# The value products of a pair of query tiles moved to the head of the next slot of the weave

**Profile.** How to read it: one execution, slowest core, us unless ns; L and a number is a source line. 1 busy time by engine, 2 the same in 40 slices (tenths; PEclk the granted TensorE clock), 3 DMA queues, 4 the chain that set the end, 5 groups by cost and what they waited for, 6 DMA issues and landing times. The chain is left out here.

```text
span 3338.9 us, 47143 instructions
## 1 busy us (share of the span) xinstructions
PE 3056.3 (92%) x17166; PEld 2574.5 (77%) x17166; DVE 1936.1 (58%) x3481; ACT 1855.8 (56%) x3441; POOL 1105.3 (33%) x642
## 2 busy tenths in 40 slices
PE   8999999999688889999999888888888999889999
PEld 6877787877578878777778777767787777778998
DVE  3655646556366556666665666666656666653233
ACT  4444344342577756665665766666656666543443
POOL 0322314133245543322323222222232332224565
PEclk9999999999689989999999999999999999999999
DMA  6664646344645443332233332322133333333443
GB/s 203 183 199 145 197 142 198 124 122 143 192 140 180 148 136 111 112 114 90 86 107 98 105 113 83 106 86 91 62 120 123 133 109 108 101 100 108 133 139 117
DMA packets 316071, 426.65 MB, mean 128 GB/s; under 512 B 18289, under 2 KB 227202, under 8 KB 314818
## 3 DMA queue, kind: packets, MB, share of 16 engines
q1 hardware_dynamic: 315842, 423.64, 40.3%
HBM read 355.03 MB, written 68.55 MB: 127 GB/s over the span
## 5 line engine op out<-in xcount | busy, mean ns | idle before, releaser
L2009 POOL TENSOR_TENSOR st_ul<-st_ur,st_uh 128x1024 fp32r<-128x1024 f32 x180 | 428.8, 2404 | 868.7 <-ACT st_uh L1796 868.7
L2016 POOL TENSOR_TENSOR st_dl<-st_dr,st_dh 128x1024 fp32r<-128x1024 f32 x180 | 429.7, 2410 | 713.5 <-ACT st_dh L1806 713.5
L1980 DVE TENSOR_TENSOR st_ya<-st_ya,st_dp 128x512 f32<-128x512 f32 x544 | 366.9, 682 | 170.1 <-PE st_dp L1697 167.8
L1890 DVE TENSOR_TENSOR_SCAN st_g<-st_z,st_g,st_a 128x511 f32<-128x511 f32 (+2 forms) x336 | 369.8, 1101 | 0.8 <-issue 0.2
L1967 DVE TENSOR_TENSOR st_tl<-st_dp,st_th 128x512 fp32r<-128x512 f32 (+2 forms) x168 | 96.9, 577 | 470.5 <-ACT st_dp L1844 470.4
L1697 PE MATMUL st_dp<-st_dh,st_th 128*128 128x512 f32 x1020 | 337.6, 405 | 0.6 <-issue 0.6
L1697 PE MATMUL st_dp<-st_dh,st_tl 128*128 128x512 f32 x1020 | 337.9, 404 | 0.0
L1697 PE MATMUL st_dp<-st_dl,st_th 128*128 128x512 f32 x1020 | 337.3, 404 | 0.0
L536 PE MATMUL fr_pj<-fr_wl,fr_xh 128*128 128x512 f32 x816 | 332.1, 407 | 0.0
L536 PE MATMUL fr_pj<-fr_wh,fr_xh 128*128 128x512 f32 x816 | 325.8, 399 | 4.0 <-DVE fr_xl L846 4.0
L536 PE MATMUL fr_pj<-fr_wh,fr_xl 128*128 128x512 f32 x816 | 323.5, 396 | 0.0
(11 more groups left out here) (174 smaller groups left out, 6391.6 us busy)
## 6 DMA issues: line engine op xcount, KB each, us to landing
st_ur<-in_w_up SPq DMA_DIRECT2D x75, 1024.0 KB, 5.2
st_dr<-in_w_down SPq DMA_DIRECT2D x75, 1024.0 KB, 4.9
fr_wr<-in_w_in SPq DMA_DIRECT2D x96, 512.0 KB, 4.7
st_v<-v_split SPq DMA_DIRECT2D x72, 256.0 KB, 5.5
v_split<-fr_vs SPq DMA_DIRECT2D x21, 512.0 KB, 3.6
st_ur<-in_w_out SPq DMA_DIRECT2D x10, 1024.0 KB, 5.1
st_dr<-in_w_out SPq DMA_DIRECT2D x10, 1024.0 KB, 5.3
fr_xb<-in_x SPq DMA_DIRECT2D x17, 512.0 KB, 4.9
```

The source lines that it names most:

```text
L1890: ins = dve.tensor_tensor_scan(g[:, u % 2, n - 2::-1], z[:, u % 2, n - 1:0:-1], a[:, u % 2, n - 2::-1], g[:, u % 2, n - 1:n], ALU.add, ALU ...
L1980: dve.tensor_tensor(part, part, dp[:, k % BANKS], ALU.add).then_inc(s_fd, 1)
L2009: pool.tensor_tensor(ul[:, c], ur[:, c], raw(uh[:, c]), ALU.subtract).then_inc(s_ul, 1)
L2016: pool.tensor_tensor(dl[:, k], dr[:, k], raw(dh[:, k]), ALU.subtract).then_inc(s_dl, 1)
```

**Starting point.**

| what | value |
|---|---|
| median of 3 runs | 3337.21 us (3334.32 to 3338.84) |
| profiled execution, its own time | 3340.73 us |
| its span in the trace | 3338.9 us |
| TensorE busy (PE) | 3056.3 us, 92% |
| VectorE busy (DVE) | 1936.1 us, 58% |
| ScalarE busy (ACT) | 1855.8 us, 56% |
| GpSimd busy (POOL) | 1105.3 us, 33% |
| mean granted TensorE clock | 0.96 of full speed |

**Computes.**

```python
def sb_block(q, q_pos, k, v, k_pos):
    z = jnp.einsum('bqhd,bkhd->bhqk', q, k) * SB_HD ** -0.5
    mask = (k_pos[None, :] < q_pos[:, None])[None, None]
    log_beta = jax.nn.log_sigmoid(z)
    l = jnp.where(mask, jax.nn.log_sigmoid(-z), 0.0)
    c = lax.cumsum(l, axis=3, reverse=True) - l
    w = jnp.where(mask, jnp.exp(log_beta + c), 0.0)
    return jnp.einsum('bhqk,bkhd->bqhd', w, v)

def finish(x, o_gla, gate, o_sb, gla_norm_g, w_out, norm2_g, w_up, w_down):
    ...
    mix = jnp.concatenate([og, o_sb.reshape(B, T, SB_WIDTH)], axis=-1).astype(x.dtype)
    h = x + mix @ w_out
    u = rmsnorm(h, norm2_g).astype(x.dtype) @ w_up
    return h + jnp.square(jax.nn.relu(u)) @ w_down
```

**Modification.** On TensorE alone, the value products of a finished pair leave the third part of the slot in which the pair's last transposes run. They come as the first thing of the following slot, where that unit is `u(3)`, ahead of the transposes of `u(2)`. Between the transposes and the value products of one unit there now lies the dense work of three parts instead of two. No instruction is added or removed, and the other engines keep their order.

```diff
             def part0(u):
+                if u(3) is not None and units[u(3)].members:
+                    values(u(3))
                 if u(2) is not None:
                     transposes(u(2))
 
@@ -1722,8 +1724,7 @@
                     logits(u(-1))
 
             def part2(u):
-                if u(2) is not None and units[u(2)].members:
-                    values(u(2))
+                pass
```

**Effect.** The kernel now needs 4.2% less time.

The changed kernel takes 3197.44 us (median; 3194.54 to 3200.82) against 3338.03 us: a ratio of 0.958, 95% interval 0.9564 to 0.9597.

What follows compares the result with a forecast made beforehand. TensorE was taken to set the pace, held mostly by the value products' wait. Closed wait 93 us plus clock 25 us minus 33 us coming back gave 85 us, hence 3252 us, range 3205 to 3310.

Steps and rivals of the forecast that it cites:

- The bound: In 2400 to 2600 us TensorE sets the pace, busy 177 of 200 us, held up mostly by one 138.4 us wait.
- The term for the closed wait: Value products' wait for the rest of the split weights: 45 of 138 us stay, a gain of 93 us.
- The clock term: On TensorE, shorter waits give back some of the granted clock that long waits cost, an estimated 25 us.
- The term for waits that come back: At the transposes, which already wait 39.2 us for the same rest, and at the logits, 33 us come back.
- the forecast delay of 1 us to the transposes: Transposes stand behind eight value products, roughly 1 us, so the next unit's split starts later.
- The rival: Split engines set the pace; 138 us reappear ahead of the transposes, loop lengthens, about 3400 us; slower given 0.06.

**Why the direction was right and the size too small.**

The main cause of the measured outcome: TensorE sat waiting for VectorE's rest of the transposed weights just ahead of the value products, and one more part of dense products between the two closed most of that wait. PE's idle time fell by 87.5 us (282.6 to 195.1), 82 us of it in this one wait, and because long waits were followed by half clock, 47 us of clock came back too, of 141 us in all.

- The bound was right. The prediction said that TensorE sets the pace here and that this wait (138.4 us in 90 waits) is what mostly holds it up. VectorE and ScalarE did the same work before and after (1936 and 1930 us, 1856 and 1859 us), and the time followed PE's waits in both directions: with the value products one part earlier than before, the waits grew by 165 us, the lost clock by 89 us, and the kernel took 3594.94 us.
- The term for the closed wait was close: 93 us forecast, 82 us measured. Comparing the mean wait (1.54 us) with a part of a slot (about 2 us) was the right reading; 56.3 us in 42 waits stayed.
- The clock term was too small: 25 us forecast, 47 us measured. It was guessed from one wait and one stretch. The trace of before held it: a mean clock of 0.96 over 3339 us is 134 us of lost clock, and 22 of the 42 stretches at half clock begin at waits of the value products for this rest. Each lasted 4.65 us on average, so these 22 alone cost about 51 us; 3 such stretches are left, and they cost 7. By the mean clocks of the other executions the whole gain of clock is about 40 us, still well above the forecast. That the waits cost this clock is shown by filling the 29 longest with small products: about 94 us of extra work took the place of 78 us of waiting, and the kernel was still 36 us faster, with 58 us less lost clock in the profiled executions.
- The term for waits that come back was wrong, and it is the step that failed most: 33 us were to return at the transposes and the logits, but the transposes' wait fell from 39.2 to 35.2 us, and that of the logits for VectorE stood at 7.4 and 7.7 us. The step took two waits for one signal as additive. The transposes need the same rest as the value products directly ahead of them, so whichever comes first pays for both: with the value products put behind the transposes, in the same later slot, the transposes wait 90.5 us, the value products have no such wait left, and the kernel takes 3195.18 us, the same. That run also shows that the forecast delay of 1 us to the transposes, from standing behind eight products, costs no time.
- Of the 56 us by which the forecast gain of 85 us fell short of 141 us, the waits that were to come back make 37 (33 forecast against, 4 gained) and the clock 22; the closed wait took 11 off, and some 8 are not assigned.
- The rival, that the split engines VectorE and ScalarE set the pace and the kernel would slow to about 3400 us, did not hold. They are busy for 60% and 58% of the changed kernel's span; the rest is late in places, not in sum.

Why the rest was late in the longest waits: GpSimd subtracts in pieces of 2.4 us, VectorE's one-column subtraction, 0.16 us at the median, is held until the piece beside it ends (for 1.9 us in one pair that was read in both kernels), and only then comes the rest. In the kernel before, 25 of the 29 waits of 2.2 us or more end within 0.8 us behind a subtraction that took over 1 us. With GpSimd's subtractions cut into quarters, order otherwise as before, that instruction took at most 0.78 us, the value products' wait fell from 138.4 to 98.4 us, and the kernel took 3270.01 us, 66 us less. The change under study leaves this hold-up as it was (mean 749 and 755 ns) and hides it behind dense work. How much of the 98.4 us of wait that the quarters leave comes from ScalarE's copies of the weights ahead of the softplus was not tried.

**What to carry to other kernels.**

Price a TensorE wait with the clock: work out lost clock as (1 - mean granted clock) x span, and see at which waits the half-clock stretches begin before guessing that term. When a consumer waits for another engine in a fixed order, moving it behind more independent work pays the wait off once, and a neighbour that needed the same signal did not bring it back here. Compare each wait with the work that would stand in front of it, not with the engines' mean load.

**What the runs showed of the hardware.**

A VectorE subtraction of 128 x 1 elements with both operands in SBUF took 0.16 us at the median, and up to 2.24 us while GpSimd subtracted 1024-wide pieces; with 256-wide pieces it was at most 0.78 us. Of the 200 in the kernel before, 78 took over 0.4 us, and every one of these ended within 0.1 us of the end of a GpSimd piece. The 512-wide rest of the weights, which reads one operand from PSUM, was not held: 35 of its 232 instructions lay wholly inside a GpSimd piece and took at most 0.69 us, as the others did.

The Trainium skill, "SBUF — State Buffer", section "Who interferes with whom", says that a VectorE instruction with two SBUF inputs contends with a GpSimd instruction that reads SBUF. Its section "Summary: rules for kernel authors" adds that the second one to issue blocks until the first finishes. The traces agree: the 78 long subtractions end with a GpSimd piece, and their longest fell from 2.24 to 0.78 us with the shorter pieces.

GpSimd's pieces cost more than their share: 745 ns for 256 columns, so 2.98 us for what one instruction of 1024 did in 2.41 us.
